# Depthwise convolution as 8 phases of 16 channels instead of 4 phases of 32, in a two-layer streaming encoder on 8 cores

## The chip, the cores and the metric

The kernel runs as one program on the 8 cores of one Trainium2 chip. Each core has TensorE (PE), VectorE (DVE), ScalarE (ACT), GpSimd (POOL), SyncE (SP, here only a DMA issuer) and 16 DMA engines. The metric is the device time of the slowest core in microseconds (us), the median of several runs. There is no traffic between cores: each computes 1024 frames of the prompt, with the frames before them that it needs, and 2 of 16 running streams.

## What is computed

Two layers. Layer 0 is sliding-window attention with a gate; layer 1, the one that is changed, is a Conformer convolution module. After each, x becomes LayerNorm(alpha * x + mixer(x)).

```
def conv_project(x, w_in):
    h = x @ w_in
    a, b, g = jnp.split(h, 3, axis=-1)
    return a * jax.nn.sigmoid(b), g
def conv_tail(u_padded, g, w_dw, b_dw, ln_g, ln_b, w_out):
    c = lax.conv_general_dilated(u_padded, w_dw[:, None, :].astype(u_padded.dtype),
                                 window_strides=(1,), padding='VALID',
                                 dimension_numbers=('NWC', 'WIO', 'NWC'),
                                 feature_group_count=CONV_CH)
    c = layer_norm(c + b_dw, ln_g, ln_b)
    return (jax.nn.silu(c) * jax.nn.silu(g)) @ w_out
```

D_MODEL and CONV_CH are 2048, the convolution is 31 taps wide and causal, its channels independent. A core has 1088 frames at this stage: 1056 of the prompt, of which 32 are the halo ahead of its own 1024, and 16 of each of two streams.

## The kernel before, in words

**Stages.** A: transposes and attention projections (lines from `stage_a`), up to about 475 us of the trace; C: attention output and first LayerNorm, to about 580; the convolution stage, to about 1016; E: scaling, swish, output projection and second LayerNorm, to the end. Each engine's program is written out by hand, in order; engines wait for each other by semaphores.

**The depthwise convolution on PE.** It is made a matrix product. A group is 32 channels; the 128 partitions hold 4 phases (frame number modulo 4) of these 32 channels. Output phase s at step t is a sum over 9 steps j of a 128 x 128 band matrix times the input at column t + j: 9 matmuls of NC = 280 columns accumulate in one bank `pc` (`depthwise(k)`, L754 to L763). The band matrices `E4` of a group (36 x 32 values a partition) are built by POOL from the taps `wpoly` (`bands`, L1352), in a ring of NE = 7. There are 64 groups, four in each of 16 channel tiles.

**What one channel tile does.** PE projects a, b and g of 128 channels, in three ranges of frames each, 16 matmuls a piece (`project`, L750). ACT makes the tanh of b (`half_tanh`) and the SiLU of g (`gate`), DVE u = a * sigmoid(b) (`gated`, L1165) into `Ust`. POOL adds the carried state rows and zeroes the halo on the first core (L1367, L1370; the latter is the halo fix, semaphore `fix_pool`). SP then stores `Ust` to DRAM (`us`, L539) and loads it back as `Up` (L544), which turns channels x phases into the group layout. Groups of tile ct run on PE two tiles later, in `conv_order`: a, b, c[0], g, a, c[1], b, g, c[2], a, b, c[3], g. In the last tile (ct = 15) the order ends with g, g, g, c[2], c[3], then the four groups d[0] to d[3] of tile 14 with transposes of `utail` between them, then the four groups of tile 15.

**After a group.** ACT writes the biased result to `cst` and its square to `sq` (L942, L945), DVE adds them into the running sums S1 and S2 (L1179, L1181); two banks `pc` alternate, and PE waits for S1 of the group before the last (`s1_dve`). SP stores `cst` to DRAM (`cs`, L524, `results_out`) and loads it back in channel layout as `Cn` (L529, `results_in`). With the sums complete, PE spreads them over the partitions (`pmask`, L801 to L805), and stage E scales `Cn` (L1241, L1244). `scaled(0)` waits for all of `Cn` before its last quarter.

**Queues.** POOL issues the converting loads itself, in its own program order: projection weights `cw` of tile ct + 2 after the last g of tile ct, the rows `Wk` of the output weights (L1281): rows 0 to 4 in tile 2, 5 to 7 in tile 14, 8 to 13 after the last bands, 14 and 15 when all of `Cn` has landed. SP issues all others, in the order of `sync_engine`.

```
            pool.wait_ge(u_dve, 3 * ct + 3)
            pool.tensor_scalar(out=U[:, :, 0:8], ...
            if 1 <= ct < 15:
                bands(ct - 1)
            if ct == 14:
                bands(14)
        bands(15)
```

## Time and profile before

| what | value |
|---|---|
| median of 3 runs | 1189.37 us (1188.51 to 1192.06) |
| the profiled execution | 1187.58 us |
| its span, first to last instruction, slowest core (6) | 1186.5 us |
| spans of the cores | 1167.3 to 1186.5 us |
| PE busy | 1113.5 us, 94% |
| DVE, ACT, POOL busy | 594.0, 437.6, 348.8 us |
| DMA packets of the core | 104305, of which 6574 under 512 B |
| mean granted TensorE clock | 0.982 |

Times in rows are microseconds from the start of the span of core 6. Busy time of PE counts overlapping matmuls once; a matmul's length holds its latency, so the pace is read from the starts. Idle time stands in brackets with what ended it.

### The profile page before, as it was taken

Reading aid. Unit: us, or ns where it says so; the run is one execution under the profiler, and the core shown is the slowest. Engines: PE = TensorE matmul, PEld = TensorE weight load, DVE = VectorE, ACT = ScalarE, POOL = GpSimd, SP = SyncE. Lnnn points to the kernel's source line nnn. Section 1 sums busy time; section 2 is a strip of 40 time slices with the busy share of each in tenths; the row PEclk is TensorE's granted clock in tenths of the full one; section 3 lists DMA queues with packets and bytes.
Section 4 is the critical chain, followed back from the end, with each engine's and each line's share of the span. In section 5 each row is a group of like instructions: output and inputs, shape, how many; then the busy total and the mean of one; then the engine's idle time right before and its main releaser. Section 6 shows DMA issues by size and latency. Waiting matters only on the chain.

```text
span 1186.5 us, 20776 instructions; the slowest of 8 cores (1167.3 to 1186.5 us)
## 1 busy us (share of the span) xinstructions
PE 1113.5 (94%) x7168; PEld 625.3 (53%) x7168; DVE 594.0 (50%) x1119; ACT 437.6 (37%) x918; POOL 348.8 (29%) x315
## 2 busy tenths in 40 slices
PE   2899799999999999999999999999999999669996
PEld 1454344444555564444556666666666666424442
DVE  1320367666888825777512322332222226379996
ACT  1211256665655411222312222222222223457773
POOL 1320111121333231000003334443333348126565
PEclk9999899999999999999999999999999999979998
DMA  9995640436940495343644986676555564962334
GB/s 131 132 165 77 116 70 4 72 45 100 142 74 6 67 244 103 142 147 137 145 74 81 133 151 107 107 124 116 95 96 94 98 109 99 175 206 96 113 116 155
DMA packets 104305, 132.40 MB, mean 112 GB/s; under 512 B 6574, under 2 KB 93230, under 8 KB 99150
## 3 DMA queue, kind: packets, MB, share of 16 engines
q0 software_dynamic: 66448, 69.54, 39.5%
q1 hardware_dynamic: 37756, 61.54, 16.7%
q8 instruction: 60, 0.98, 0.3%
q14 instruction: 41, 0.34, 0.1%
HBM read 172.03 MB, written 29.70 MB: 170 GB/s over the span
## 4 chain that ended last, share of the span: by engine, by line
PE 81%; DMA 6%; DVE 6%; issue 4%; ACT 2%; POOL 0%; SPq 0%; DVEq 0%; ACTq 0%; POOLq 0%
PE psA L621 26%; PE pC L733 10%; PE pa L750 10%; PE pg L750 10%; PE pb L750 10%; PE pc L762 5%; DMA xb<-xcat 4%; PE pE L837 2%; PE pS L639 2%; DMA cs<-cst 2%; PE pOD L657 1%; DVE x32e L1033 1%; DVE zt L1241 1%; ACT zt L985 1%; PE psQ L697 1%
## 5 line engine op out<-in xcount | busy, mean ns | idle before, releaser
L621 PE MATMUL psA<-W,B 128*128 128x512 bf16 x896 | 210.0, 389 | 16.4 <-ACT B L852 11.3
L621 PEld LDWEIGHTS psA<-W,B 128*128 128x128 bf16 x896 | 85.5, 100 | 122.9 <-issue 34.1
L1352 POOL TENSOR_TENSOR E<-cmask,wpolys 128x1152 bf16<-128x1152 bf16 x64 | 133.9, 2122 | 3.0 <-PE pc L762 2.6
L750 PE MATMUL pa<-x1T,cw 128*128 128x368 bf16 (+1 forms) x768 | 127.5, 319 | 0.3 <-issue 0.3
L750 PE MATMUL pb<-x1T,cw 128*128 128x368 bf16 (+1 forms) x768 | 125.8, 316 | 0.0
L621 PE MATMUL psA<-B,W 128*128 128x368 bf16 x768 | 125.8, 319 | 0.0
L750 PE MATMUL pg<-x1T,cw 128*128 128x368 bf16 (+1 forms) x768 | 125.5, 316 | 0.0
L837 PE MATMUL pE<-Wk,G 128*128 128x512 bf16 x448 | 99.5, 385 | 5.0 <-DVE x32e L1033 4.8
L750 PEld LDWEIGHTS pa<-x1T,cw 128*128 128x128 bf16 x768 | 75.2, 98 | 43.4 <-issue 0.4
L750 PEld LDWEIGHTS pb<-x1T,cw 128*128 128x128 bf16 x768 | 74.7, 97 | 42.4
L621 PEld LDWEIGHTS psA<-B,W 128*128 128x128 bf16 x768 | 72.3, 98 | 46.8 <-issue 6.1
L750 PEld LDWEIGHTS pg<-x1T,cw 128*128 128x128 bf16 x768 | 74.7, 97 | 41.5
L1143 DVE RECIPROCAL rD<-Dsb 128x256 f32<-128x256 f32 (+1 forms) x55 | 89.2, 1622 | 9.7 <-DVE Dsb L1132 9.6
L1179 DVE SCALAR_TENSOR_TENSOR S<-pc,bpolys,S 128x280 f32<-128x280 f32 x64 | 32.6, 509 | 115.2 <-ACT sq L945 114.7
L1314 POOL CAST t<-t 128x512 bf16<-128x512 f32 x46 | 28.3, 616 | 208.4 <-DVE t L1104 208.4
L930 ACT ACTIVATE sig<-pb 128x368 f32<-128x368 f32 (+1 forms) x48 | 22.7, 473 | 168.0 <-PE pb L750 167.9
L762 PE MATMUL pc<-Up,E 128*128 128x280 bf16 x576 | 79.1, 282 | 3.1 <-DVE S L1179 2.9
L1165 DVE SCALAR_TENSOR_TENSOR Ust<-sig,pa 128x368 bf16<-128x368 f32 x32 | 17.2, 537 | 121.9 <-ACT sig L930 121.9
L837 PEld LDWEIGHTS pE<-Wk,G 128*128 128x128 bf16 x448 | 44.0, 99 | 60.8 <-issue 10.3
L1181 DVE TENSOR_TENSOR S<-S,sq 128x280 f32<-128x280 f32 x64 | 73.6, 1150 | 0.0
L1320 POOL TENSOR_TENSOR B<-tg,B 128x368 bf16<-128x368 f32 x48 | 42.4, 883 | 102.5 <-DVE tg L1121 102.5
L882 ACT ACTIVATE P<-pS,kmBs 128x256 bf16<-128x256 f32 (+1 forms) x152 | 70.7, 465 | 0.0
(152 smaller groups left out, 1491.1 us busy)
## 6 DMA issues: line engine op xcount, KB each, us to landing
cw<-cwin POOLq DMA_DIRECT2D x16, 1536.0 KB, 13.7
W<-wina POOLq DMA_DIRECT2D x20, 1024.0 KB, 16.1
x32c<-xcat SPq DMA_DIRECT2D x9, 1024.0 KB, 5.7
x1s<-x32c SPq DMA_DIRECT2D x9, 1024.0 KB, 3.9
x32e<-x1s SPq DMA_DIRECT2D x8, 1024.0 KB, 5.4
y_p<-x32e SPq DMA_DIRECT2D x8, 1024.0 KB, 3.9
xb<-xcat POOLq DMA_DIRECT2D x10, 512.0 KB, 11.9
us<-Ust SPq DMA_DIRECT2D x64, 72.0 KB, 5.9
```

Source lines behind the costliest of these rows:

```text
L621: ins = pe.matmul(psA[c % 2][:, 0:cols], lhsT=lhsT(kk), rhs=rhs(kk), start=(kk == 0), stop=(kk == 15))
L733: ins = pe.matmul(pC[(g + 2) % 6][0:m, :], lhsT=B2[:, kk, c0:c0 + m], rhs=W[:, kk, :], start=(kk == 0), stop=(kk == 15))
L750: ins = pe.matmul(phases(p[it % 2], n), lhsT=cw[ct % 2][:, kk, col * 128:(col + 1) * 128], rhs=x1T[:, kk, :, t0:t0 + n], start=(kk == 0), ...
L762: ins = pe.matmul(pc[k % 2][:, 0:NC], lhsT=E4[k % NE][:, 4 * (8 - j):4 * (8 - j) + 4, :], rhs=Up[ct % 3][:, b, j:j + NC], start=(j == 0), ...
L837: ins = pe.matmul(pE[cg][0:m, :], lhsT=h_tile(kk), rhs=Wk[kk][:, cg * 512:(cg + 1) * 512], start=(kk == 0), stop=(kk == 15))
L882: act.activation(out=P2[k % 2][:, h * n4:(h + 1) * n4], in_=pS[u % 3][:, 256:256 + n4], func=AF.Exp, bias=kmB[:, bcol:bcol + 1], scale=0.1 ...
L1143: dve.reciprocal(out=rD[:, 0:n4], in_=Dsb[:, 0:n4]).then_inc(rcp_dve, 1)
L1179: dve.scalar_tensor_tensor(out=S1[:], in0=pc[k % 2][:, 0:NC], scalar=bpoly[:, k:k + 1], in1=S1[:], op0=OP.add, op1=OP.add).then_inc(s1_dve, 1)
L1181: dve.tensor_tensor(out=S2[:], in0=S2[:], in1=sq[k % 2][:], op=OP.add).then_inc(s2_dve, 1)
L1314: pool.tensor_copy(out=t16[r % 4][:], in_=t32[r % 2][:]).then_inc(q16_pool, 1)
L1320: pool.tensor_tensor(out=att, in0=tg[m % 2][:, 0:n], in1=att, op=OP.mult).then_inc(gated_pool, 1)
L1352: pool.tensor_tensor(out=E4[k % NE][:], in0=cmask[:].unsqueeze(1).broadcast_to([128, 36, 32]), in1=wpoly[:, k, :].unsqueeze(2).broadcast_t ...
```

## The change

Constants: NU (input columns of a phase) 288 to 144, NC (output columns) 280 to 140, NE (ring of bands) 7 to 10. A group is now 16 channels with 8 phases, 128 groups, handled in pairs: `depthwise(k)` runs groups 2k and 2k + 1 into the two halves of one bank, 5 matmuls of 140 columns each. x1T, G4, Ust, Up and Cn have 8 phases in place of 4, so moves to and from DRAM have runs of 140 to 144 elements of 2 bytes. What was one DMA for each 32 channels (L539, L529) is one for each 16, and a `cst` store carries two halves. ACT and DVE use the bias of each half, so their operations on `pc` are doubled, at half the size. S1 and S2 are folded once at the end. `cwout` is laid out as 4 blocks of 512 columns; a load is 4 DMAs with 1 KB to a row. Rows 0 to 4 are loaded one in each of tiles 2 to 6. POOL builds the bands of tile ct - 1 ahead of its wait for u of tile ct. `cst` and `pmask` move in memory; the masks come from a new input `phases`.

```diff
-NU = 288
-NC = 280
-NE = 7
+NU = 144
+NC = 140
+NE = 10
...
-RANGES = ((0, 92), (92, 92), (184, 88))
+RANGES = ((0, 46), (46, 46), (92, 44))
...
 def results_out(ct):
-                sp.dma_start(out=cs[ct % 2][b], in_=cst[k][:]).then_inc(c_st[k], 16)
+                sp.dma_start(out=cs[ct % 2][2 * b:2 * b + 2].rearrange("g p t -> p g t"), in_=cst[k][:]).then_inc(c_st[k], 16)
 def results_in(ct):
-                sp.dma_start(out=Cn[32 * b:32 * b + 32, ct, :, :],
-                             in_=cs[ct % 2][b].rearrange("(s c) t -> c s t", s=4)).then_inc(c_ld[ct % 2], 16)
+                for g in (2 * b, 2 * b + 1):
+                    sp.dma_start(out=Cn[16 * g:16 * g + 16, ct, :, :],
+                                 in_=cs[ct % 2][g].rearrange("(s c) t -> c s t", s=8)).then_inc(c_ld[ct % 2], 16)
...
-            for b in range(4):
-                sp.dma_start(out=us[ct % 2].rearrange("(s c) b t -> b c s t", s=4)[b],
-                             in_=Ust[ct % 2][32 * b:32 * b + 32, :, :]).then_inc(us_st[ct % 2], 16)
+            for b in range(8):
+                sp.dma_start(out=us[ct % 2].rearrange("(s c) b t -> b c s t", s=8)[b],
+                             in_=Ust[ct % 2][16 * b:16 * b + 16, :, :]).then_inc(us_st[ct % 2], 16)
...
 def depthwise(k):
-            pe.wait_ge(e_pool, k + 1)
             if k >= 2:
                 pe.wait_ge(s1_dve, k - 1)
-            for j in range(9):
-                ins = pe.matmul(pc[k % 2][:, 0:NC], lhsT=E4[k % NE][:, 4 * (8 - j):4 * (8 - j) + 4, :],
-                                rhs=Up[ct % 3][:, b, j:j + NC], start=(j == 0), stop=(j == 8))
+            for g in (2 * k, 2 * k + 1):
+                pe.wait_ge(e_pool, g + 1)
+                for j in range(5):
+                    ins = pe.matmul(pc[k % 2][:, NC * (g % 2):NC * (g % 2) + NC],
+                                    lhsT=E4[g % NE][:, 8 * (4 - j):8 * (4 - j) + 8, :],
+                                    rhs=Up[ct % 3][:, g % 8, j:j + NC], start=(j == 0), stop=(j == 4))
             ins.then_inc(conv_pe, 1)
...
 def load_cout(k, dst, k0, k1):
-        pool.dma_start(out=dst, in_=cwout[k0 * 128:k1 * 128, :].rearrange("(k p) n -> p k n", p=128)
-                       ).then_inc(co_ld[k], 16)
+        for c in range(4):
+            pool.dma_start(out=dst[:, :, 512 * c:512 * c + 512],
+                           in_=cwout[c, k0 * 128:k1 * 128, :].rearrange("(k p) n -> p k n", p=128)).then_inc(co_ld[k], 16)
...
 def bands(ct):
-            for k in range(4 * ct, 4 * ct + 4):
+            for k in range(8 * ct, 8 * ct + 8):
                 if k >= NE:
-                    pool.wait_ge(conv_pe, k - NE + 1)
+                    pool.wait_ge(conv_pe, (k - NE) // 2 + 1)
...
             for b in range(2):
...
+            if ct >= 1:
+                bands(ct - 1)
             pool.wait_ge(u_dve, 3 * ct + 3)
...
-                if ct == 2:
-                    load_cout(0, Wk0[:], 0, 5)
-            if 1 <= ct < 15:
-                bands(ct - 1)
-            if ct == 14:
-                bands(14)
+                if 2 <= ct < 7:
+                    load_cout(0, Wk0[:, ct - 2:ct - 1, :], ct - 2, ct - 1)
         bands(15)
```

**POOL, end of the last channel tile.** The names: `Ust1` holds u of tile 15 (COPY adds the state, TENSOR_SCALAR is the halo fix), `E4_n` is buffer n of the ring of bands, `Wk9` takes rows 8 to 15 of the output weights. Before:

```order
L1367 COPY Ust1_118<-stT_112 128x4x8 [waits us_st1]
L1367 COPY Ust1_118<-stT_112 128x4x8
L1370 TENSOR_SCALAR Ust1_118<-Ust1_118,hvs_57 128x4x8 [waits u_dve]
L1352 TENSOR_TENSOR E4_4_133<-cmask_52,wpolys_119 128x1152 [waits conv_pe]
L1352 TENSOR_TENSOR E4_5_134<-cmask_52,wpolys_119 128x1152 [waits conv_pe]
L1352 TENSOR_TENSOR E4_6_135<-cmask_52,wpolys_119 128x1152 [waits conv_pe]
L1352 TENSOR_TENSOR E4_0_129<-cmask_52,wpolys_119 128x1152 [waits conv_pe]
L1281 DMA Wk9_146<-cwout 128x3x2048 [waits g_pe,up_ld0]
```

With the change, from the last two bands of tile 14 on:

```order
L1375 TENSOR_TENSOR E4_8_130<-cmask_52,wpolys_120 128x640 [waits conv_pe]
L1375 TENSOR_TENSOR E4_9_131<-cmask_52,wpolys_120 128x640 [waits conv_pe]
L1395 TENSOR_SCALAR Ust1_118<-Ust1_118,hvs_57 128x8x4 [waits u_dve]
L1375 TENSOR_TENSOR E4_0_122<-cmask_52,wpolys_120 128x640 [waits conv_pe]
L1375 TENSOR_TENSOR E4_1_123<-cmask_52,wpolys_120 128x640 [waits conv_pe]
L1375 TENSOR_TENSOR E4_2_124<-cmask_52,wpolys_120 128x640 [waits conv_pe]
L1375 TENSOR_TENSOR E4_3_125<-cmask_52,wpolys_120 128x640 [waits conv_pe]
L1375 TENSOR_TENSOR E4_4_126<-cmask_52,wpolys_120 128x640 [waits conv_pe]
L1375 TENSOR_TENSOR E4_5_127<-cmask_52,wpolys_120 128x640 [waits conv_pe]
L1375 TENSOR_TENSOR E4_6_128<-cmask_52,wpolys_120 128x640 [waits conv_pe]
L1375 TENSOR_TENSOR E4_7_129<-cmask_52,wpolys_120 128x640 [waits conv_pe]
L1304 DMA Wk9_150<-cwout 128x3x512 [waits g_pe,up_ld0]
```

The fix has moved behind all bands of tile 14; the last two before it, for groups 118 and 119, reuse buffers 8 and 9, which c[2] (groups 108 and 109) reads, and c[2] stands behind all projections of the tile.

**PE, inside a channel tile.** From a projection of a to one of b, with a depthwise group between them; `pc1` is the bank, `Up` the input. Before:

```order
L750 MATMUL pa1<-x1T_98,cw0_114 128x368 [waits u_dve]
L750 MATMUL pa1<-x1T_98,cw0_114 128x368 x15
L762 MATMUL pc1<-Up2_138,E4_5_134 128x280 [waits e_pool,s1_dve]
L762 MATMUL pc1<-Up2_138,E4_5_134 128x280 x8
L750 MATMUL pb1<-x1T_98,cw0_114 128x368 [waits sig_act]
L750 MATMUL pb1<-x1T_98,cw0_114 128x368 x15
```

With the change:

```order
L753 MATMUL pa1<-x1T_98,cw0_114 128x368 [waits u_dve]
L753 MATMUL pa1<-x1T_98,cw0_114 128x368 x15
L766 MATMUL pc1<-Up2_142,E4_6_128 128x140 [waits s1_dve,e_pool]
L766 MATMUL pc1<-Up2_142,E4_6_128 128x140 x4
L766 MATMUL pc1<-Up2_142,E4_7_129 128x140 [waits e_pool]
L766 MATMUL pc1<-Up2_142,E4_7_129 128x140 x4
L753 MATMUL pb1<-x1T_98,cw0_114 128x368 [waits sig_act]
L753 MATMUL pb1<-x1T_98,cw0_114 128x368 x15
```

Nine matmuls of 280 columns have become two runs of five of 140; the order of projections and groups is the same.

## Rows read from the trace of the kernel before

**Rows 1.** The page, part 4: the chain that ended last, share of the span by engine.
```profile
PE 81%; DMA 6%; DVE 6%; issue 4%; ACT 2%; POOL 0%; SPq 0%; DVEq 0%; ACTq 0%; POOLq 0%
```

**Rows 2.** Busy time by stretch: PE, PEld, DVE, ACT, POOL in us, PEclk, DMA share, GB/s.
```profile
800.00:900.00 100.00, 100.00 (x683) 66.28 (x682) 27.42 (x54) 23.59 (x52) 36.06 (x31) 1.00 0.56 99
```

**Rows 3.** Timeline, PE, inside channel tile 8: start us, length us, instruction, count.
```profile
844.86 2.66 PE L750 MATMUL pb<-x1T,cw 128*128 128x368 bf16 x16
847.35 1.24 PE L762 MATMUL pc<-Up,E 128*128 128x280 bf16 x9
848.43 2.66 PE L750 MATMUL pg<-x1T,cw 128*128 128x368 bf16 x16
```

**Rows 4.** Timeline, PE, end of the convolution stage.
```profile
998.75 2.31 PE L762 MATMUL pc<-Up,E 128*128 128x280 bf16 x18
...
1009.40 1.24 PE L762 MATMUL pc<-Up,E 128*128 128x280 bf16 x9
...
1014.08 1.24 PE L762 MATMUL pc<-Up,E 128*128 128x280 bf16 x9 [0.35 <-DVE S L1179]
```

**Rows 5.** Timeline, DVE: the first scaling that needs the last Cn.
```profile
1036.99 0.69 DVE L1241 TENSOR_TENSOR zt<-Cn,pR 128x512 f32<-128x512 bf16 x1 [10.44 <-DMA Cn<-cs]
```

**Rows 6.** Chain that ended last, 1012 to 1040 us: start us, length us, what.
```profile
1013.32 19.81 DMA cs<-cst
```

**Rows 7.** Timeline, PE: 16 transposes of 128 columns, then the next group.
```profile
565.16 1.06 PE L716 MATMUL pT<-identb,x1b 128*128 128x128 bf16 x16
566.05 7.07 PE L733 MATMUL pC<-W,B 128*128 128x512 bf16 x32
```

**Rows 8.** Groups by line and form: count, busy us, mean ns, idle us before.
```profile
L1352 POOL TENSOR_TENSOR E<-cmask,wpolys 128x1152 bf16<-128x1152 bf16 x64 | 133.9, 2122 | 3.0 <-PE pc L762 2.6
...
L762 PEld LDWEIGHTS pc<-Up,E 128*128 128x128 bf16 x576 | 55.4, 97 | 21.4 <-issue 5.0
...
L942 ACT ACTIVATE cst<-pc,bpolys 128x280 bf16<-128x280 f32 x64 | 31.6, 494 | 72.2 <-PE pc L762 72.2
...
L882 ACT ACTIVATE P<-pS,kmBs 128x64 bf16<-128x64 f32 x16 | 5.2, 322 | 0.0
```

**Rows 9.** DMA queues, 843 to 862 us: packets, MB, share of 16 engines.
```profile
q0 software_dynamic: 2064, 1.57, 57.4%
q1 hardware_dynamic: 1574, 1.02, 21.1%
```

**Rows 10.** DMA queue of the 64 to 96 B packets, 6 to 12 us.
```profile
q1 hardware_dynamic: 576, 0.06, 13.4%
```

**Rows 11.** Timeline, SP's queue, tile 15: stores of u, load of Up.
```profile
995.53 1.76 SPq L539 DMA_DIRECT2D us<-Ust  x4
999.42 0.34 SPq L544 DMA_DIRECT2D Up<-us  x1
```

**Rows 12.** DMA issues: count, KB each, median us from issue to landing.
```profile
Up<-us SPq DMA_DIRECT2D x16, 288.0 KB, 4.8
```

**Rows 13.** Timeline, POOL, channel tiles 14 and 15.
```profile
976.07 16.65 POOL L1352 TENSOR_TENSOR E<-cmask,wpolys 128x1152 bf16<-128x1152 bf16 x8
...
995.12 0.29 POOL L1370 TENSOR_SCALAR Ust<-Ust,hvs 128x32 bf16<-128x32 bf16 x1 [1.88 <-DVE utail L1170]
...
1006.77 1.61 POOL L1281 DMA_DIRECT2D Wk<-cwout  x2
```

**Rows 14.** Timeline, DVE, the addition into S2 beside POOL's run.
```profile
982.35 10.68 DVE L1181 TENSOR_TENSOR S<-S,sq 128x280 f32<-128x280 f32 x1
```

**Rows 15.** DMA queues, 1012 to 1018 us.
```profile
q0 software_dynamic: 194, 0.79, 89.1%
q1 hardware_dynamic: 194, 0.10, 8.2%
```

**Rows 16.** DMA queue of the 1 KB packets, 12 to 18 us.
```profile
q0 software_dynamic: 791, 0.80, 99.5%
```

**Rows 17.** Timeline, PE, the second output tile's start.
```profile
1060.03 2.29 PE L837 MATMUL pE<-Wk,G 128*128 128x512 bf16 x5 [4.23 <-DVE x32e L1033]
```

More of the change, by code:

```diff
@@ L560, in load_xe @@
                 s, half = TILES_E[n]
[L561 to L562 removed]
+                r0 = 64 + 2 * s + half
+                sp.dma_start(out=x32e[n % 3][:], in_=x1s[r0:r0 + 1017:8, :]).then_inc(xe_ld[n % 3], 16)
         def store_y(n):
@@ L573, in store_y @@
                 s, half = TILES_E[n]
-                r0 = s + 512 * half
-                sp.dma_start(out=y_p[r0:r0 + 509:4, :], in_=x32e[n % 3][:]).then_inc(y_st[n % 3], 16)
+                r0 = 2 * s + half
+                sp.dma_start(out=y_p[r0:r0 + 1017:8, :], in_=x32e[n % 3][:]).then_inc(y_st[n % 3], 16)
         sp.wait_ge(conv_pe, 64)
@@ L1178, in sums @@
                 dve.wait_ge(s2_dve, k + 1)
-            dve.scalar_tensor_tensor(out=S1[:], in0=pc[k % 2][:, 0:NC], scalar=bpoly[:, k:k + 1], in1=S1[:],
-                                     op0=OP.add, op1=OP.add).then_inc(s1_dve, 1)
+            for g in range(2):
+                cols = slice(NC * g, NC * g + NC)
+                ins = dve.scalar_tensor_tensor(out=S1[:, cols], in0=pc[k % 2][:, cols],
+                                               scalar=bpoly[:, 2 * k + g:2 * k + g + 1], in1=S1[:, cols],
+                                               op0=OP.add, op1=OP.add)
+            ins.then_inc(s1_dve, 1)
             dve.tensor_tensor(out=S2[:], in0=S2[:], in1=sq[k % 2][:], op=OP.add).then_inc(s2_dve, 1)
         for ct in range(16):
+            if ct == 12:
+                dve.wait_ge(e_pool, 64)
+                dve.tensor_copy(out=pmask[:], in_=phase_c[:, 16:24].unsqueeze(2).broadcast_to([128, 8, 128])
+                                ).then_inc(const_dve, 1)
             for part, r in conv_order(ct):
@@ L1199, in vector_engine @@
             sums(60 + b)
+        dve.wait_ge(s1_dve, 64)
+        dve.wait_ge(s2_dve, 65)
+        dve.tensor_tensor(out=S1[:, 0:NC], in0=S1[:, 0:NC], in1=S1[:, NC:2 * NC], op=OP.add)
+        dve.tensor_tensor(out=S2[:, 0:NC], in0=S2[:, 0:NC], in1=S2[:, NC:2 * NC], op=OP.add).then_inc(s2_dve, 1)
         def variance(s):
@@ L1401, in gate_out @@
                     pool.wait_ge(sw_act, 4 * n + q + 1)
-                    out = h = G4[:, 4 * q:4 * q + 4, s, 8 + 128 * half:136 + 128 * half]
+                    out = h = G4[:, 4 * q:4 * q + 4, 2 * s + half, 4:132]
                     zq = z[:, 4 * q:4 * q + 4, :]
```

224 lines of the change are left out of this document (117 added, 107 removed).

## Prediction

> **What bounds the kernel now.** I read first the chain that ended last: TensorE (PE) holds 81% of it and VectorE (DVE) and DMA 6% each [rows 1]. Next the table by stretches: in the convolution stage PE is busy 100.00 of 100 us at a granted clock of 1.00 (2.4 GHz), while DVE, ScalarE (ACT) and GpSimd (POOL) have 60% of their time free or more and the DMA share is 0.56 [rows 2]. So there PE's columns are the price, and what other engines do is free as long as it comes in time. Third, the timeline around the end of the stage. After the last projections ten depthwise groups remain, from 998.75 to the last one's start at 1014.08: 1.7 us a group instead of 1.08 [rows 3, 4], and then a wait that is no longer PE's takes over: the reloaded results Cn are late, DVE sits 10.44 us before its scaling at 1036.99, and the chain there is one DMA from 1013.32 to 1033.1 [rows 5, 6]. From that point to the end PE and DVE go about in step, so what moves 1036.99 moves the end.
>
> **PE in the interleaved part.** A depthwise group takes 848.43 - 847.35 = 1.08 us for 9 matmuls of 280 columns: 120 ns each [rows 3]. The new group is 10 matmuls of 140. 128-column matmuls, each with a weight load of its own, start every 0.89/16 = 55.7 ns [rows 7]; on the line between 128 and 280 columns 140 come to 61 ns, the group to 0.61 us. Saved: 0.47 us. The 54 groups up to the second of the last channel tile stand between projections and pay on the path: 54 x 0.47 = **-25.4 us**. Bounds: 58 ns (280 columns halved, less the row's small fixed part) gives -27, 63.5 ns (the slope between 280 and 368 columns, [rows 3]) gives -24. The projections keep their columns; they are read as 8 runs of 46 and no longer 4 runs of 92. 4 runs of 92 cost 155.6 ns for 368 columns [rows 3], which is already on the line, so I take nothing.
>
> The Trainium skill ("TensorE: Matmul & The Clock Gate", Back-to-back issue gap) says that in a stream of load and matmul pairs a matmul of 128 columns comes every 81 ns or so. By that the group would be some 0.83 us and the saving 54 x 0.25 = 13.5 us; [rows 7] has the same pairs at 55.7 ns, and I go by them.
>
> **What the cover has to hold.** A channel tile, nine projection pieces of 2.49 us or a little less and four groups of 1.08 [rows 3], falls from 26.4 to 24.5 us. POOL builds 8 bands of 640 elements instead of 4 of 1152 at 2122 ns [rows 8]; scaled with a fixed 0.25 us that is 1.3 us each, 10.4 us a tile against 8.5. They now stand ahead of the wait for u, in pairs released by c[0], c[1] and c[2]; the last pair ends some 19 us into the tile, and u is ready at about 23: covered, with 3.5 us to spare. ACT: an evacuation of 280 columns takes 494 ns, one of 64 takes 322 [rows 8], so 140 take 0.38; the four of a group need 1.25 us instead of 0.89, free inside the stage. DMA: 3072 packets of 280 to 288 B a tile instead of 1536 of 560 to 576 B. The old ones cost 21.1% x 304 / 1574 = 41 ns of an engine [rows 9], packets of 64 to 96 B cost 13.4% x 96 / 576 = 22 ns [rows 10]; between them I take 30. A tile then needs (3072 x 30 + 2048 weight packets x 85 ns [rows 9]) / 16 = 16.6 us, 18 with Up, and the early output rows add 3.7 in five tiles: under 24.5. SP issues 8 more DMAs a tile at 0.45 us [rows 11], 3.6 us, before Up, which has over 10 us of slack. One more load on the first semaphore is followed by waits for x anyway. All this: 0.
>
> **The last channel tile.** I count from the start of c[2] (998.75, [rows 4]). Before, the halo fix ran at 995.12, 3.6 us ahead of it, and its first store was issued at 995.53. Now bands 8 and 9 of the piece shown stand before that fix, and they reuse buffers that c[2] reads: they start at 0.93, end at 3.5, and the fix ends at 3.9. Eight stores instead of four put Up's issue 3.9 + 1.8 us behind the first [rows 11], and with 4.8 us of landing [rows 12] Up is there at 14.6; the group that needs it began at 10.65 [rows 4]. There is a second brake. DVE's addition into S2, 280 columns like that into S1, lasted 10.68 us from 982.35, until POOL's run of 8 bands ended at 992.7 [rows 13, 14]. The eight bands of the last tile now follow the fix, released two by two by c[3], d[0], d[1], d[2], so POOL runs on and DVE is held in S2 while S1 of the next group, whose end frees PE's bank, stands behind it. Stepped through: S2 of c[2] asks at 2.9 and gets in at POOL's pause at 9.1, when two released pairs after the fix are done; S1 of c[3] then frees d[1], which starts at 10.3, d[2] at 11.3; the last two pairs run to 16.4 and hold S2 of d[1] as long; the first group of tile 15 starts at 17.6, later than Up asks, and the last at about 22.2 (before 15.3). POOL comes to the weight load at 16.5 (before 8.0, [rows 13]).
>
> **The DMAs behind it.** From then on rows 8 to 13 of the output weights share the engines with the last two tiles' results: in 1012 to 1018 the two queues alternate, 194 packets each, 89.1% and 8.2% of 96 us, which is 441 ns for 4 KB and 41 for 560 B [rows 15]. Smaller weight packets let results through sooner, but both are wanted, and the sum is what counts. Before: (768 x 441 + 2048 x 41) / 16 = 26.4 us from 1007.7, 1034.1; seen 1036.8. Now 3072 packets of 1 KB and 4096 of 280 B. 1 KB costs 121 ns under full load (99.5% x 96 / 791, [rows 16]) or 113 from [rows 9] by bytes; at 117 the sum is (359 + 123) / 16 = 30.1 us, from 17.4 on: 47.5, and 1 more for gaps, 48.5. Before it was 38.2. So **+10.3 us**. Ends: +4.6 (no hold on DVE, 113 and 22 ns) and +15.3 (121 and 39 ns, gaps as before).
>
> **After it.** S1 and S2 are folded by two more DVE additions and the sums take 32 small matmuls for 16: ahead of the late Cn, with 10 us of cover, 0; if Cn came early they would cost 1. The sample tile has 16 DVE operations for 8, on a full DVE: **+1 us**. Weight rows 14 and 15 come in four issues after Cn; when PE had used them it waited 4.23 us for DVE [rows 17], so 2 or 3 us more are hidden, 0 (end: +2).
>
> **Sum:** -25.4 + 10.3 + 1.0 = -14.1 us. The profiled execution took 1187.58 us (span 1186.5), which gives 1173.5; the median of the runs shown, 1189.37, is 1.8 above it, so **1175 us**. Alone, this case spans 1167 to 1184. A measurement of this kernel tells about 0.3%, 3.6 us, from nothing.
>
> **Rivals.**
> A. The forecast, 62%.
> B. The tail gives nothing away, as DVE slips in between POOL's short bands and the results pass the 1 KB packets: 1189.4 - 25.4 + 1 = 1165, a little less if Cn comes earlier than before. For it: the new bands are short, and a weight packet holds a result up for 0.12 us and no longer 0.44. Against: the fix stands behind c[2] in any case, and the packets add up. 10%.
> C. **Slower, by weight loads** that set PE's pace. A load is shown as 97 ns long [rows 8]; at that, 10 make 0.97 us, the saving is 6 us and the time 1189.4 - 6 + 11.3 = 1195, slower. Against it: [rows 7]. 4% for that; 5% for a pace half way, 79 ns, which saves 0.29 us a group, 15.7 in all: 1185. By the 81 ns of the Trainium skill (page and section above) it would be 1189.4 - 13.5 + 11.3 = 1187.
> D. **Slower, by small packets.** If 280 B cost not 30 but 66 ns, a tile needs (3072 x 66 + 188000) / 16 = 24.5 us of DMA and the engines become the stage's bound. At 82 (twice the 41 of [rows 9]) it is 27.5 us a tile, 13 x 3.0 = 39 us more, and the tail grows by 4096 x 52 / 16 = 13: 1175 + 52 = 1227. PE would then wait for cw or Up. Against: 64 B packets cost 22 ns; but those are reads into SBUF and two thirds of these are writes to DRAM. 9%.
> The Trainium skill ("DMA: Bandwidth & Descriptors", Specifications) asks for 512 B or more and says that below it the engine reads, modifies and writes. No row of before shows a 280 B write to DRAM.
> E. The tail goes wrong further (Up, DVE's hold and Wk one behind the other) and eats 20 us or more: 1184 to 1193, 10%. That is also where it ends if the early one-row loads or the 1 KB packets do not do what the words say; nothing in the stage waits for them.
>
> **The numbers.** Faster by over 0.3% (below 1185.8): A, B, most of the half-way case and a third of E, 0.79. Within: 0.08. Slower: the rest of C, D and some of E, 0.13. The range 1163 to 1189 holds A, B's middle, the half-way case and half of E; out are D, C's end and B's low side.
>
> **What would show it.** Depthwise matmuls at 61 ns and a tile of 24.5 us with PE at 100%; the fix of the last tile after c[2]; PE idle before the group that reads the last Up, or before d groups with S1 as releaser and S2 additions of several us beside POOL; weight DMAs at about 16 us after c[2]; Cn's wait longer than 10.44 us. I am wrong if PE shows waits inside the stage (DMA or bands late), if 140-column matmuls start more than 70 ns apart, or if Cn lands no later after c[2] than before.

## The result, and the profile after

The changed kernel is slower. The first timing gave 1199.86, 1206.31 and 1211.42 us against 1186.78 to 1192.06 before, a ratio of 1.014 (95% interval 1.0073 to 1.0207). Executions in which the cores of a die ran longer at a lower granted clock are left out of every ratio here. Timed again and more often, it is 1196.16 against 1185.85 us (medians): 1.0095 (1.0071 to 1.0118). The forecast was 1175 us.

Four marks split the profiled execution (1206.31 us, slowest core 3, span 1205.3 us, so 10 us above that second median) and the one before (core 6, 1186.5 us): the first projection of the convolution stage, the start of c[2] in the last channel tile, the start of DVE's scaling that needs the last Cn, and the end.

| stretch | before, us | after, us | difference | forecast |
|---|---|---|---|---|
| start to the first projection | 581.2 | 583.5 | +2.3 | 0 |
| to c[2] | 417.6 | 408.7 | -8.9 | -25.4 |
| to the scaling that waits for Cn | 38.2 | 57.9 | +19.7 | +10.3 |
| to the end | 149.5 | 155.2 | +5.7 | +1.0 |

The +2.3 us at the start is no more than executions differ by: over all versions the cores that begin the stage late do so between 576 and 584 us.

The page of after, part 4, shares of the span by engine and by line:

```profile
PE 70%; DMA 14%; DVE 5%; SPq 5%; issue 4%; ACT 1%; POOL 0%; DVEq 0%; ACTq 0%; POOLq 0%
PE psA L624 26%; PE pC L736 10%; PE pg L753 7%; PE pa L753 7%; PE pb L753 7%; DMA cs<-cst 4%; DMA us<-Ust 3%; PE pE L847 2%; PE pc L766 2%; PE pS L642 2%; SPq L532 2%; SPq L542 2%; DMA Wk<-cwout 2%; PE pOD L660 1%; DVE x32e L1047 1%
```

DMA was 6% and SP's queue 0% [rows 1]; now 14% and 5%. What PE gave up did not go to another engine but to transfers and to the engine that issues them.

The timeline of PE inside the stage (start us, us, instruction, count, idle before and what ended it):

```profile
639.29 2.66 PE L753 MATMUL pg<-x1T,cw 128*128 128x368 bf16 x16
641.78 2.81 PE L753 MATMUL pa<-x1T,cw 128*128 128x368 bf16 x16
644.43 0.77 PE L766 MATMUL pc<-Up,E 128*128 128x140 bf16 x10
645.04 2.80 PE L753 MATMUL pb<-x1T,cw 128*128 128x368 bf16 x16
...
761.05 2.66 PE L753 MATMUL pb<-x1T,cw 128*128 128x368 bf16 x16
771.07 1.32 PE L766 MATMUL pc<-Up,E 128*128 128x140 bf16 x10 [7.36 <-DMA Up<-us]
772.18 4.75 PE L753 MATMUL pg<-x1T,cw 128*128 128x368 bf16 x16
776.77 2.78 PE L753 MATMUL pa<-x1T,cw 128*128 128x368 bf16 x16
```

The group takes 645.04 - 644.43 = 0.61 us, 61 ns a matmul [rows 3 had 120]. But a projection of the middle range takes 644.43 - 641.78 = 2.65 us where the first range of the same width takes 2.49. And PE stands 7.36 us for Up; behind it the group takes 1.11 us and the next piece 776.77 - 772.18 = 4.59 us, as the granted clock is 0.50 (1.2 GHz) from 771 to 775 us and 1.00 again from 777 on. These two things are the 16.5 us that this stretch misses its forecast by: the middle range some 6.5 us, this stop 7.36 + 0.50 + 2.10 = 10.0.

SP's queue around that wait, and POOL's halo fix that it starts from:

```profile
690.64 5.15 SPq L542 DMA_DIRECT2D us<-Ust  x8
705.70 0.34 SPq L547 DMA_DIRECT2D Up<-us  x1
...
735.19 2.25 SPq L526 DMA_DIRECT2D cs<-cst  x4
745.80 7.40 SPq L532 DMA_DIRECT2D Cn<-cs  x8
753.36 5.11 SPq L542 DMA_DIRECT2D us<-Ust  x8
761.95 0.34 SPq L547 DMA_DIRECT2D Up<-us  x1
```
```profile
732.40 0.29 POOL L1395 TENSOR_SCALAR Ust<-Ust,hvs 128x32 bf16<-128x32 bf16 x1 [3.83 <-DVE utail L1178]
```

The fix is done at 732.7; SP takes up the stores 20.7 us later, because it first waits for cs stores to land (2.25 us of issue, then nothing until 745.80) and issues eight Cn loads. Up is issued 29.3 us after the fix. Before, Up was issued 10 to 15 us after the fix, and 18 to 21 in tile 3, behind the early weight rows.

The last channel tile: PE and POOL, then DVE, then PE in stage E:

```profile
992.12 1.39 PE L766 MATMUL pc<-Up,E 128*128 128x140 bf16 x20
...
1010.11 2.49 PE L766 MATMUL pc<-Up,E 128*128 128x140 bf16 x20 [8.92 <-DMA Up<-us]
```
```profile
993.04 2.47 POOL L1375 TENSOR_TENSOR E<-cmask,wpolys 128x640 bf16<-128x640 bf16 x2 [10.40 <-PE pc L766]
995.50 0.48 POOL L1395 TENSOR_SCALAR Ust<-Ust,hvs 128x32 bf16<-128x32 bf16 x1
995.95 10.88 POOL L1375 TENSOR_TENSOR E<-cmask,wpolys 128x640 bf16<-128x640 bf16 x8
1010.53 6.22 POOL L1304 DMA_DIRECT2D Wk<-cwout  x8 [3.70 <-DMA Up<-us]
```
```profile
996.48 1.04 DVE L1193 TENSOR_TENSOR S<-S,sq 128x280 f32<-128x280 f32 x1
...
1050.06 0.69 DVE L1263 TENSOR_TENSOR zt<-Cn,pR 128x512 f32<-128x512 bf16 x1 [17.30 <-DMA Cn<-cs]
```
```profile
1073.29 3.57 PE L837 MATMUL pE<-Wk,G 128*128 128x512 bf16 x8 [10.77 <-DMA Wk<-cwout]
```

The fix stands behind c[2] and its two bands, as forecast. Up is there 18.0 us after c[2] (forecast 14.6), the weight rows are issued at 18.4 (forecast 16.5), Cn waits 17.30 us [rows 5 had 10.44]. The addition into S2 beside POOL's eight bands takes 1.04 us, not 10 [rows 14]. New in stage E is the last row above: PE waits 10.77 us for weight rows 14 and 15; before, the same matmuls waited 5.75:

```profile
1052.23 3.57 PE L827 MATMUL pE<-Wk,G 128*128 128x512 bf16 x8 [5.75 <-DMA Wk<-cwout]
```

Cores differ. Those that begin the stage early (568 to 575 us, four of eight here) have shorter waits: on core 7 Up is waited for 3.16 us in the last tile and Cn lands 1016.89 - 968.30 = 48.6 us after c[2]. That the forecast said 48.5 is chance: it was added up for a late core, with 38.2 before, and the early cores took 33.1 to 34.6 before, so they lost some 15 us here and not 10.3. The time is that of the late ones, where Cn lands 55.4 to 59.1 us after c[2].

On three of the four late cores the packets themselves were dearer. Cores 0 (late) and 7 (early) issue the weight rows at the same place, 14.7 and 14.6 us after c[2] (1005.59 - 990.92, 982.89 - 968.30). Packets, MB and share of 16 engines in 10 us behind that issue, core 0 (1006 to 1016), then core 7 (984 to 994):

```profile
q0 software_dynamic: 438, 0.43, 61.8%
q1 hardware_dynamic: 273, 0.07, 7.7%
```
```profile
q0 software_dynamic: 1320, 1.30, 86.3%
q1 hardware_dynamic: 1246, 0.31, 23.3%
```

A 1 KB packet cost 61.8% x 160 / 438 = 226 ns of an engine on core 0 and 105 on core 7; the forecast took 117. On core 0 Cn landed 1048.67 - 990.92 = 57.8 us after c[2]. Behind the same issue it was 212 ns on core 5 (1003 to 1013) and 166 on core 6 (1005 to 1015), but 132 on core 3 (1011.5 to 1021.5), which issues the rows only at 18.4.

### The profile page after: what moved, and what is told of

It is laid out like the page before. It is cut to its first block, busy times and chain, and to the rows that moved or that the text cites. A ratio compares the mean times of both kernels' runs of the same rounds, so it can differ in the third digit from the quotient of the medians.

```text
span 1205.3 us, 21525 instructions; the slowest of 8 cores (1177.3 to 1205.3 us)
## 1 busy us (share of the span) xinstructions
PE 1100.2 (91%) x7264; PEld 616.4 (51%) x7264; DVE 585.3 (49%) x1183; ACT 456.2 (38%) x1046; POOL 389.0 (32%) x410
## 3 DMA queue, kind: packets, MB, share of 16 engines
q1 hardware_dynamic: 64524, 61.59, 19.7%
## 4 chain that ended last, share of the span: by engine, by line
PE 70%; DMA 14%; DVE 5%; SPq 5%; issue 4%; ACT 1%; POOL 0%; DVEq 0%; ACTq 0%; POOLq 0%
PE psA L624 26%; PE pC L736 10%; PE pg L753 7%; PE pa L753 7%; PE pb L753 7%; DMA cs<-cst 4%; DMA us<-Ust 3%; PE pE L847 2%; PE pc L766 2%; PE pS L642 2%; SPq L532 2%; SPq L542 2%; DMA Wk<-cwout 2%; PE pOD L660 1%; DVE x32e L1047 1%
## 5 line engine op out<-in xcount | busy, mean ns | idle before, releaser
L624 PE MATMUL psA<-W,B 128*128 128x512 bf16 x896 | 209.8, 389 | 20.1 <-ACT B L862 14.1
L1375 POOL TENSOR_TENSOR E<-cmask,wpolys 128x640 bf16<-128x640 bf16 x128 | 159.3, 1271 | 113.1 <-PE pc L766 113.1
L753 PE MATMUL pg<-x1T,cw 128*128 128x368 bf16 (+1 forms) x768 | 129.6, 322 | 0.0
L1189 DVE SCALAR_TENSOR_TENSOR S<-pc,bpolys,S 128x140 f32<-128x140 f32 x128 | 40.6, 359 | 148.6 <-ACT sq L958 148.3
L753 PEld LDWEIGHTS pa<-x1T,cw 128*128 128x128 bf16 x768 | 74.4, 98 | 45.0 <-issue 0.4
L766 PE MATMUL pc<-Up,E 128*128 128x140 bf16 x640 | 51.9, 231 | 20.7 <-DMA Up<-us 16.3
L890 ACT ACTIVATE P<-pS,kmAs 128x256 bf16<-128x256 f32 (+1 forms) x152 | 69.6, 458 | 1.9
```

The lines of the kernel that those rows point to most:

```text
L624: ins = pe.matmul(psA[c % 2][:, 0:cols], lhsT=lhsT(kk), rhs=rhs(kk), start=(kk == 0), stop=(kk == 15))
L753: ins = pe.matmul(phases(p[it % 2], n), lhsT=cw[ct % 2][:, kk, col * 128:(col + 1) * 128], rhs=x1T[:, kk, :, t0:t0 + n], start=(kk == 0), ...
L766: ins = pe.matmul(pc[k % 2][:, NC * (g % 2):NC * (g % 2) + NC], lhsT=E4[g % NE][:, 8 * (4 - j):8 * (4 - j) + 8, :], rhs=Up[ct % 3][:, g % ...
L890: act.activation(out=P1[k % 2][:, h * n4:(h + 1) * n4], in_=pS[u % 3][:, 0:n4], func=AF.Exp, bias=kmA[:, bcol:bcol + 1], scale=0.125)
L1189: ins = dve.scalar_tensor_tensor(out=S1[:, cols], in0=pc[k % 2][:, cols], scalar=bpoly[:, 2 * k + g:2 * k + g + 1], in1=S1[:, cols], op0=O ...
L1375: pool.tensor_tensor(out=E4[k % NE][:], in0=cmask[:].unsqueeze(1).broadcast_to([128, 40, 16]), in1=wpoly[:, k, :].unsqueeze(2).broadcast_t ...
```

## The experiments

Ratios are to the kernel before, timed beside each run. Three of the single mends of the changed kernel (ranges, 4 KB rows, SP's order: 1.0065 to 1.0070) have intervals that overlap that of 1.0095, so each of their 3 us holds only as far as its trace shows where it comes from; the moved fix and the version with three things mended are clear of it. The first four runs share a chip; the others ran on three more. "After c[2]" is from the start of c[2] in the last tile to DVE's first scaling behind Cn, on a core that begins late unless said.

**The changed kernel beside the others.**

> The changed kernel itself, timed beside the next three. Theory: 1.014 of the kernel before, as in its first timing, and the same four places in the trace: a wait for Up around 730 to 785 us, a wait for Up at the first group of the last tile, Cn over 10 us later after c[2] than before, and stage E 5 us longer. Rival (the four places are chance of one execution): the ratio moves by over 1% and at least one of the places is empty.

Ratio 1.0095, for 1.014. In the profiled execution four of eight cores wait more than 3 us for Up between 733 and 787 us (10.24 us the longest, on core 5), and on core 5 Cn lands 57.7 us after c[2]. The four places are no chance; how many cores meet the first varies between executions: none or one in the profile of each of the next three runs, which keep SP's order.

**Ranges 44, 48, 44.**

```diff
-RANGES = ((0, 46), (46, 46), (92, 44))
+RANGES = ((0, 44), (44, 48), (92, 44))
```

> The frame ranges of the projections start at columns 0, 44 and 92 of a phase instead of 0, 46 and 92 (44, 48 and 44 columns a phase; 1088 in all as before). Theory: a piece of 368 columns that starts at column 46 (92 bytes) is the only slow one (2.62 us beside 2.49), so the middle piece, now 384 columns from byte 88, takes 2.60 and the first 2.39: 0.4 us less a channel tile, 24.55 for 24.95, 6 us over the stage. Rival (runs of 46 or 48 columns are slow wherever they start, or the middle piece is slow for its buffer): the middle piece takes 2.75 and the tile stays at 24.95.

1.0067 (1.0050 to 1.0084), 3 us less by the ratios, half of what was expected. The middle piece of 384 columns:

```profile
856.73 2.55 PE L753 MATMUL pg<-x1T,cw 128*128 128x352 bf16 x16
859.11 2.83 PE L753 MATMUL pa<-x1T,cw 128*128 128x384 bf16 x16
861.78 0.77 PE L766 MATMUL pc<-Up,E 128*128 128x140 bf16 x10
```

It takes 2.67 us, not the 2.60 that 6.8 ns a column (for the 16 matmuls) give, so a start at 92 bytes is not the whole cause. Counted in 32-byte blocks it fits. The runs of a piece begin at byte 272 s (s is the phase, 0 to 7) plus the start of its range: in the slow piece of the change and in this one all eight runs touch four blocks each, 32 in all, and they take 2.61 to 2.65 and 2.67 us though one has 368 columns and the other 384; the pieces at 6.8 ns a column touch 28 or fewer. The version below was laid out by that count.

**The fix ahead of the last two bands.**

```diff
+                bands(ct - 1, 0, 8 if ct < 15 else 6)
             pool.wait_ge(u_dve, 3 * ct + 3)
...
+        bands(14, 6, 8)
         bands(15)
```

> In the last channel tile the halo fix stands before the two bands of groups 118 and 119 again; all else as changed. Theory: the fix comes some 8 us earlier, at the end of u, Up is there before its first group, the 9 us wait of core 3 (3.4 on the fast cores) before that group is gone, the last group starts 4 to 9 us sooner, and Cn's wait ends sooner by 3 to 9 us; time 4 to 8 us less. Rival (the end is set by the weight and result DMAs, not by when the groups end): the wait for Up goes, but Cn lands at the same distance from c[2] and the time moves by less than 2 us.

1.0015 (0.9999 to 1.0031): 9.5 us less, the largest gain of a single mend. PE's wait for Up is gone, the last pair starts 14.9 us after c[2] (992.41 - 977.55, core 1) for 23.4, and Cn lands after 48.7 us (1026.21) for 57.9. The weight rows are issued 14.6 us after c[2], no sooner than on core 0 of the changed kernel, but a weight packet costs 74.4% x 160 / 891 = 134 ns in 993 to 1003 us and not 226:

```profile
q0 software_dynamic: 891, 0.88, 74.4%
```

On cores that begin early the rival is right: on core 0 it lands at 1015.15 - 965.14 = 50.0, no sooner than on core 0 of the changed kernel (1016.28 - 967.42 = 48.9), and a weight packet there costs 147 ns (980.7 to 990.7).

**Weights in 4 KB rows.**

```diff
-        for c in range(4):
-            pool.dma_start(out=dst[:, :, 512 * c:512 * c + 512],
-                           in_=cwout[c, k0 * 128:k1 * 128, :]...
+        pool.dma_start(out=dst, in_=cwout[k0 * 128:k1 * 128, :]...
```

> Output weights in one DMA with 4 KB a row again, still one early row in each of tiles 2 to 6; all else as changed. Theory (the number of weight packets and of POOL's issues costs where weights are waited for): the last two rows land in about 15 us instead of 20 to 23, PE's wait for them falls from 10.8 to 5 or less, the 8 issues of 6.2 us after the last bands become 2 of 1.6, time 4 to 7 us less. Rival (4 KB packets hold the results up, as in the kernel before, where the last store took 19.8 us): Cn lands 3 us later or more and the time stays within 2 us.

1.0065 (1.0043 to 1.0087), 3.6 us less by the ratios. Stage E is 152.5 us long (1036.76 to 1189.3) for 155.2, and the wait for rows 14 and 15 is

```profile
1052.18 3.57 PE L837 MATMUL pE<-Wk,G 128*128 128x512 bf16 x8 [5.99 <-DMA Wk<-cwout]
```

Cn lands after 56.3 us: the larger packets did not hold it up.

**Only the traffic of u and the results, in the kernel before.**

```diff
-                sp.dma_start(out=Cn[32 * b:32 * b + 32, ct, :, :],
-                             in_=cs[ct % 2][b]...
+                for h in range(2):
+                    sp.dma_start(out=Cn[32 * b:32 * b + 32, ct, :, 140 * h:140 * h + 140],
+                                 in_=cs[ct % 2][b][h]...
```

(the stores of u alike; `cs` and its stores in rows of 140)

> The kernel before with only the traffic of u and of the results changed: each store of u and each load of Cn in two DMAs of half the length, each store of cst in rows of 140, so 16 KB... that is 280 to 288 B packets and the DMA counts of the change, with 4 phases, 9 matmuls and the old weights. Theory (small packets cost little by themselves, about 30 ns of an engine, and only where weights and results share the engines, and SP issues 8 more loads there): Cn lands 3 to 6 us later after c[2], nothing moves inside the stage, ratio 1.002 to 1.005. Rival (small packets are the main loss of the change): PE waits for Up or cw inside the stage on several cores, ratio 1.010 or more.

1.0108 (1.0087 to 1.0129): 12.8 us, more than twice the expected. Nothing moved inside the stage. Cn landed 1044.80 - 996.45 = 48.4 us after c[2], with the weights issued at 8.0 as before; the early cores lost as much (42.2 to 43.2 us for 33.1 to 34.6). SP's queue, and the DMA queues at 1010 to 1016 and at 1030 to 1044 us (packets, MB, share of 16 engines):

```profile
1009.93 24.09 SPq L524 DMA_DIRECT2D cs<-cst  x8
1034.11 8.50 SPq L531 DMA_DIRECT2D Cn<-cs  x16
```
```profile
q0 software_dynamic: 225, 0.92, 91.7%
q1 hardware_dynamic: 180, 0.05, 5.9%
...
q1 hardware_dynamic: 3673, 1.00, 52.3%
```

A result packet costs 5.9% x 96 / 180 = 31 ns, but while the weights run it gets about one turn for each weight packet of 91.7% x 96 / 225 = 391 ns. Later, with work in both queues, the counts are equal, 333 and 332 here in 1015.5 to 1025.5 us, and 429 and 429 in the kernel before in 1018 to 1028 (core 6):

```profile
q0 software_dynamic: 333, 1.30, 95.2%
q1 hardware_dynamic: 332, 0.08, 6.9%
```
```profile
q0 software_dynamic: 429, 1.69, 96.2%
q1 hardware_dynamic: 429, 0.21, 10.6%
```

Twice as many packets means that most of them are left when the weights are through, and then SP needs 8.50 us to issue 16 loads while the engines are half idle. A sum of packets by their durations has neither. These two causes are read from the rows; no run took them apart.

**SP's order.**

```diff
+            if 2 <= ct < 15:
+                results_in(ct - 2)
             sp.wait_ge(us_st[ct % 2], 128 * (ct // 2 + 1))
...
                 results_out(ct - 1)
-                results_in(ct - 1)
```

> The changed kernel; SP now issues the Cn loads of a tile one tile later, between the stores of u and the wait for their landing, so that neither landing is waited for with nothing else to issue. Theory (the wait for Up inside the stage is SP's serial round of stores, landing, Up, cs stores, landing, Cn loads, which takes 28 to 35 us in the tiles with an early weight row and so falls behind PE's 25): no core waits for Up between 640 and 990 us, SP issues the first store of u within 1 us of the fix in every tile; the end of the kernel (the last two tiles) is unchanged, ratio 1.003 to 1.009. Rival (the engines are full there, DMA share 0.85, and Up is late for their sake): cores that start the stage last still wait 4 to 10 us for Up.

1.0070 (1.0057 to 1.0083), 3 us less by the ratios, on another chip. No core waits for Up inside the stage, and SP takes up the stores 0.8 or 0.9 us after the start of the fix in every tile from 2 to 14 of every core (4.6 to 27 us in the changed kernel), though the DMA share there is as high (0.85 in 700 to 800 us on core 1, for 0.89 on core 3 of the changed kernel). So SP's lag is its round. But the wait of PE that follows from it was also nearly absent in the profiles of the ranges, of the moved fix and of the 4 KB rows (one core each at most, 3.42 us the longest), which keep SP's order, so this run does not settle how much time it costs.

**Three things mended: the fix, 4 KB rows, ranges 48, 48, 40.**

> The changed kernel with three things mended: the fix ahead of the bands of groups 118 and 119, the output weights in 4 KB rows and single DMAs, and frame ranges of 48, 48 and 40 columns a phase (starts at 0, 96 and 192 bytes). Theory: with every run of the ranges inside as few 32-byte pieces as its length asks, all pieces run at 6.8 ns a column, 2.60, 2.60 and 2.17 us, the tile takes 24.5 us; with 9 us from the fix and 4 from the weights the time falls by 18 us or so from the changed kernel, ratio 0.993 to 0.997. Rival (the gains lie in the shadow of Cn's landing): Cn's wait grows by what PE gains, ratio 1.000 or more.

**0.9887** (0.9871 to 0.9903), 1172.06 against 1185.75 us: it beats both kernels. The pieces of 384 columns take 2.60 us, those of 320 take 2.17 or 2.18:

```profile
871.49 2.34 PE L753 MATMUL pg<-x1T,cw 128*128 128x320 bf16 x16
873.67 2.76 PE L753 MATMUL pa<-x1T,cw 128*128 128x384 bf16 x16
876.27 2.76 PE L753 MATMUL pb<-x1T,cw 128*128 128x384 bf16 x16
878.87 0.78 PE L766 MATMUL pc<-Up,E 128*128 128x140 bf16 x10
```

On its slowest core (3) the stage up to c[2] takes 392.1 us, 25.5 less than before: the forecast's -25.4. Cn still lands 47.3 us after c[2] for 38.2, and stage E takes 152.5.

**The weights issued earlier.**

```diff
-        bands(15)
+        bands(15, 0, 4)
...
         load_cout(3, Wk9[:, 3:6, :], 11, 14)
+        bands(15, 4, 8)
```

> As the kernel with three things mended, and POOL issues weight rows 8 to 13 between the fourth and the fifth band of the last tile, no longer after the eighth. Theory (from the issue of these rows to Cn's landing the DMA engines are the bound, the two queues alternating packet by packet, so that the landing counts from the issue): the issue comes 5 to 7 us earlier after c[2] and Cn lands 4 to 7 us earlier, ratio 0.988 to 0.992. Rival (Cn is bound by the last groups and SP's own stores and 32 issues): Cn lands less than 2 us earlier; and a group of the last tile waits for its bands.

0.9921 (0.9901 to 0.9941), 4 us worse than without it, with intervals that just touch. The issue comes at 9.1 us after c[2] (980.55 - 971.50, core 6) for 14.6. Early cores gain by it (Cn lands after 41.1 to 44.3 us for 43.4 to 44.9), late ones do not (48.4 to 49.9 for 45.7 to 48.3), and groups wait for bands. So on late cores Cn does not count from that issue.

**Only the weights, in the kernel before.**

> The kernel before with only the output weights as changed: rows of 1 KB, four DMAs a load, rows 0 to 4 one in each of tiles 2 to 6. Theory (1 KB packets let the results of 560 B pass, one packet of each queue in turn, but the last two rows take 5 us longer to land): Cn lands 3 to 8 us earlier after c[2] than the 38.2 of before, PE waits 8 to 12 us for rows 14 and 15 instead of 5.75, and the two about cancel: ratio 0.996 to 1.002. Rival (the weights' packets are a large part of the loss on their own): ratio 1.005 or more.

1.0121 (1.0094 to 1.0148), worse than expected by over 10 us. The cause is inside the stage, in each of tiles 2 to 6. PE, then POOL:

```profile
656.66 2.66 PE L750 MATMUL pb<-x1T,cw 128*128 128x368 bf16 x16
660.77 1.24 PE L762 MATMUL pc<-Up,E 128*128 128x280 bf16 x9 [1.46 <-POOL E L1353]
```
```profile
654.98 1.23 POOL L1277 DMA_DIRECT2D cw<-cwin  x1 [2.15 <-PE pg L750]
656.21 2.16 POOL L1282 DMA_DIRECT2D Wk<-cwout  x4
658.35 8.37 POOL L1353 TENSOR_TENSOR E<-cmask,wpolys 128x1152 bf16<-128x1152 bf16 x4
```

A load is now four issues on POOL, one load in each of five tiles, and they stand ahead of the bands that PE needs next. From the first projection to c[2] it takes 1005.18 - 578.27 = 426.9 us (core 5) for 417.6.

**The same with the bands ahead of the wait for u.**

> The kernel before with the weights as changed (1 KB rows, one early row in each of tiles 2 to 6) and with the bands of tile ct - 1 ahead of the wait for u, as changed. Theory (in the run without the moved bands PE waited 1.7 to 2.1 us for bands in each of tiles 2 to 6, as POOL's four extra issues of 2.2 us stood ahead of them, 10 us in all): these waits are gone, Cn lands about 37 us after c[2], stage E stays 6 us longer by the last two rows, ratio 1.003 to 1.006. Rival (the loss is in the transfers, not in POOL's order): ratio 1.009 or more.

1.0034 (1.0022 to 1.0046). The waits for bands are gone, and the stretch to c[2] is 996.58 - 579.34 = 417.2 us. Cn lands 35.7 us after c[2] (1032.30 - 996.58, core 0), 2.5 earlier than before, and stage E is 6 us longer, with PE waiting 7.22 and 5.95 us for weight rows. The moved bands are worth some 10 us, by the ratios (on two chips) and by the two stretches, but only against the four issues.

**Four cs buffers, with halved packets.**

```diff
-    cs = ... for i in range(2)]
+    cs = ... for i in range(4)]
...
-                if ct >= 2 and b == 0:
-                    sp.wait_ge(c_ld[ct % 2], 128 * (ct // 2))
+                if ct >= 4 and b == 0:
+                    sp.wait_ge(c_ld[ct % 2], 128 * (ct // 2 - 1))
```

> The kernel before with halved packets and doubled DMAs of u and results (the one that lost 13 us), and four DRAM buffers cs instead of two, so that the stores of the last tile do not wait for the Cn loads of tile 13. Theory (the small packets' 10 us in the tail are one chain: every result packet waits for a 4 KB weight packet, and stores and loads wait for each other's landing): Cn lands 3 to 6 us earlier than with two buffers (48.3 us after c[2] on the cores that start last), ratio 1.005 to 1.008. Rival (the results need the turns of their queue and the order does not matter): within 1.5 us, ratio 1.010 or more.

1.0184 (1.0143 to 1.0226), on another chip than the run with two buffers, so the ratios can't be compared. Cn lands 49.3 us after c[2] (core 1) for 48.4: the rival. Waits for Up of 1.14 to 8.48 us appeared between 687 and 724 us on cores 1, 4 and 7.

**Four cs buffers, in the version with three things mended; then with SP's order too.**

> The changed kernel with the three things mended (ratio 0.989), and four DRAM buffers cs. Theory: as for the kernel before with four buffers, Cn lands 3 to 6 us earlier after c[2] (47 us on the cores that start last) and the ratio is 0.984 to 0.986. Rival (order does not matter): 0.988 to 0.990.

> The last kernel with SP's order as well: Cn loads of a tile issued behind the next stores of u. Theory (inside the stage SP lags up to 16 us on some cores of the kernel with three things mended, under the 30 at which PE begins to wait, so the order brings no mean gain there): the first store of u follows the fix by under 1 us in every tile, no PE wait, the time within 2 us of the last kernel's, fewer high runs. Rival (the lag is carried into the last tiles): 3 us or more less.

0.9986 (0.9953 to 1.0020) and 0.9919 (0.9893 to 0.9945), on that same chip. Cn lands 48.2 us after c[2] (core 0, first of the two): no gain. In the first, six cores wait 1 to 5 us for Up; in the second SP takes up the stores over 1 us after the fix in four tiles of all cores together, and PE waits mostly for `cw` instead, a load that POOL issues, the longest time (core 5)

```profile
779.62 4.14 PE L754 MATMUL pa<-x1T,cw 128*128 128x384 bf16 x16 [4.33 <-DMA cw<-cwin]
```

So with SP nearly in time PE still waits for transfers, and SP's order only moves part of the wait. In these three runs the chip and the number of buffers differ from the runs that they are compared with; which of the two brought the waits and the higher ratios is not shown.

**The mended version again, and two variants.**

> The version with three things mended, once more beside its variants. Theory: 0.989 to 0.992 of before, below it on any chip; on a chip where transfers are slower, waits for Up of 1 to 5 us between 730 and 790 us on some cores. Rival (its first result was a lucky chip): above 0.996.

0.9888 (0.9873 to 0.9902), as the first time. Two cores of its profiled execution wait over 5 us for Up, one of them 9.85 us.

> The same with SP's order (Cn loads of a tile one tile later). Theory: the first store of u follows the fix by under 1 us, no core waits over 2 us for Up inside the stage, the highest spans fall by 0 to 4 us, ratio 0.002 lower or equal. Rival (the engines, not SP, are short there): waits for cw and Up of the same size remain and the ratio is the same or higher.

0.9898 (0.9884 to 0.9913): SP is in time everywhere and no core waits for Up, but the time is the same within the intervals.

```diff
-        for i in range(2):
-            pool.wait_ge(c_ld[i], 1024)
+        pool.wait_ge(c_ld[0], 1024)
         load_cout(4, Wk9[:, 6:8, :], 14, 16)
```

> The version with three things mended; POOL issues weight rows 14 and 15 when tile 14's Cn has landed, not when tile 15's has too. Theory (PE's wait for these rows sets the first output tile, and the engines have room as the last loads are spread by SP's issue): the issue comes 2 to 8 us earlier after c[2], PE's wait for the rows falls from 5 us towards 0, ratio 0.001 to 0.003 lower. Rival (they delay the last Cn by as much): Cn lands 2 us or more later and the ratio is the same.

0.9930 (0.9906 to 0.9953), not better. The issue comes 44.9 us after c[2] for 47.7, but PE waits 8.23 us for the rows for 6.04: they land when they did.

## Why the prediction was wrong, point by point

The forecast was -14.1 us. It failed in three terms that it put at nothing (the reads of the projections, SP's issues, the last weight rows) and in the size of the largest one, from the issue of the weights to Cn's landing. Of its own signs of being wrong, waits of PE inside the stage came (7.36 us).

The parts, taken together from the runs: -25.4 (groups), +6.5 (middle range, 48 pieces by 0.12 to 0.15 us), +12.8 (small packets, measured in the kernel before), +9.5 (fix), +3.6 (1 KB rows), +3 (SP's round), in sum +10; measured are +11.3 us (1.0095 of 1185.85). They were measured in different surroundings, so the closeness is not proof of each: without the three mended parts the list leaves -9.6 us, and the version with these three mended has -13.4 (0.9887).

**Depthwise groups: right.** 61 ns a matmul as taken from [rows 7]; the mended version shows the -25.4 whole. The rival of slow weight loads falls. The 81 ns of the Trainium skill for 128 columns ("TensorE: Matmul & The Clock Gate", Back-to-back issue gap) is not borne out by the trace: 55.7 ns for 128 columns [rows 7], 61 for 140.

**"They are read as 8 runs of 46 and no longer 4 runs of 92 ... I take nothing": wrong, +6.5 us.** The middle range went from 2.49 to 2.61 to 2.65 us a piece. The step compared only numbers of runs on [rows 3], and not where a run of the middle range begins.

**"What the cover has to hold ... All this: 0": wrong in one of its terms.** Bands took 1.27 us (forecast 1.3), a small packet 24.1% x 304 / 2576 = 28 ns in 843 to 862 us (forecast 30), and an evacuation of 140 columns 374 ns (0.38). The failing term is "SP issues 8 more DMAs a tile ... before Up, which has over 10 us of slack". The slack of Up was right for one tile, but SP's queue is a serial round, and what it lost in one tile it carried into the next: 5, 8, 11, 21, 23 us behind the fix in tiles 2 to 6 on core 3. The run with SP's order shows that this lag is SP's own; the wait for Up that follows is 10.0 us of the profiled execution, and some 3 us of the median by ratios whose intervals overlap.

**The last channel tile: the fix right, the hold of DVE wrong, and luck on core 3.** Fix after c[2]: shown, with its price of 9.5 us by the run that moved it. The hold came from one row [rows 14] and did not come back beside bands half as long; additions into S2 took at most 1.98 us. On core 3 the first group of tile 15 starts 18.0 us after c[2] for a forecast of 17.6, but it waits for Up, which landed 7.7 us after its issue and not 4.8 [rows 12], and not for S1: two errors that cancel. On cores 0 and 5 it starts at 14.2.

**"The DMAs behind it": too short, by 8 to 12 us on late cores.** The step has 30.1 us for the packets and 1 for gaps, from just behind the issue of the weights to Cn. From the issue it was 34.0 us on core 7 (982.89 to 1016.89), 39.5 on core 3 (1010.53 to 1050.06) and 43.1 on core 0 (1005.59 to 1048.67); the 57.9 after c[2] lies beyond the term's own end of 53.5 (38.2 + 15.3). Two sizes were wrong. The step added packets by their durations, which gives 4096 x 30 - 2048 x 41 ns over 16 engines, 2.4 us, for the halving; alone it cost 10.2 us after c[2], which the rows put down to turns between queues and SP's 16 issues. And it took 117 ns for a 1 KB packet, which cost 226 on core 0 in the first 10 us; with the fix moved it was 134 on a late core, and the 9 us were back. On core 3 (132 ns) that does not explain the 39.5. Core 7 meets 48.5 by luck, as said above: the weights were issued 14.6 us after c[2] for 16.5, and the rest took 34.0 for 32.

**Rival D, slower by small packets: right in name, wrong in mechanism.** It asked for 66 ns or more a packet and full engines in the stage; a packet cost 28 to 31 ns. The Trainium skill ("DMA: Bandwidth & Descriptors", Specifications) asks for 512 B or more for the full rate. By the byte the trace agrees: 280 B took 28 to 31 ns and 560 B 41, so twice the packets came at some three quarters of the price each. No run here shows what the engine does inside such a packet.

**Stage E: +1 forecast, +5.7 measured.** "2 or 3 us more are hidden, 0 (end: +2)" failed: PE could use the last rows 22.9 us after the first issue (1050.43 to 1073.29), before after 14.9, and PE's own wait went to 10.77 us. With 4 KB rows that wait was 5.99 us again and the ratio 3.6 us lower.

**The bands built ahead** were forecast to be free, and they are; that they are needed by the one-row loads was not seen.

What stays open: why late cores lose 9 to 10 us more by a late fix than early ones, with weight packets up to twice as dear on three of them, and why an earlier issue of the weights helps the early ones only. With the fix moved the packets got cheaper on a late core (226 to 134 ns) and dearer on an early one (105 to 147), as if the cores shared something; no run tested that. The count of 32-byte blocks fits all kinds of pieces that ran and was used to lay out a faster version, but it was not tested against another rule. The mended version still has 9 us more than before between c[2] and Cn.
